# Slot tables by matrix products, expert rows accumulated in DRAM, and modulation rows in four column tiles, in a hybrid attention and mixture-of-experts layer

## The edit

The modulation rows' products take 32 columns of `silu(c)`, and four consecutive products go to the four column tiles (partitions 0, 32, 64 and 96 of one PSUM bank); VectorE copies the bank and one product with a selection matrix adds the four parts into all partitions. The token and the gate of each slot are computed by products of one-hot matrices (position in block, block) and stay in SBUF; a slot without a token gets a row of 128 added ones behind the tokens. The gates divided by `ALPHA` scale a block's rows at its eviction, and GpSimd adds them to `x1_dram` with an accumulating scatter in place of the store; a first such scatter adds zeros to 16 spare rows. The zeroing of `y_dram` is gone. The last stage loads all eight tiles of `x1_dram` into buffers of their own, and norms each without gathers, with `EPS / ALPHA**2`.

```diff
+            ch.link(dve.memset(sel[:, :], 0.0))
+            for q in range(4):
+                dve.memset(sel[32 * q:32 * q + 1, :], 1.0).then_inc(a2["bc_rdy"], 1)
             for k in range(KD):
-                ins = dve.tensor_copy(sbc[:, k, :], silu_c[:, k, 0:1].broadcast_to([P, P]))
+                ins = dve.tensor_copy(sbc[:, k, :], silu_c[:, k, 0:1].broadcast_to([P, 32]))
...
+            def row_parts(n):
+
+                dve.wait_ge(a2["row_mm"], 2 * n + 2)
+                if n >= 2:
+                    dve.wait_ge(a2["row_sel"], n - 1)
+                dve.tensor_copy(rpart[:, n % 2, :], ps[:, n % 2, :]).then_inc(a2["row_cp"], 1)
+
             def row(n):
-                dve.wait_ge(a2["row_mm"], 2 * n + 2)
+                dve.wait_ge(a2["row_sel"], n + 1)
                 m = (mrow[:, n // 2, :] if n < 6 else g2t[:, :])[:, (n % 2) * 512:(n % 2 + 1) * 512]
                 dve.tensor_tensor(m, m, ps[:, n % 2, :], ALU.add).then_inc(a2["row_out"], 1)
 
...
-                    row(k // (KD // EARLY))
+                    row_parts(k // (KD // EARLY))
+            for n in range(EARLY):
+                row(n)
...
                 if u in ROW_SLOTS:
-                    row(EARLY + ROW_SLOTS.index(u))
+                    row_parts(EARLY + ROW_SLOTS.index(u))
+                if u - 1 in ROW_SLOTS:
+                    row(EARLY + ROW_SLOTS.index(u - 1))
...
-                    mm = pe.matmul(ps[:, n % 2, :], sbc[:, k, :], ring[:, i % 2, (k % 4) * 512:(k % 4 + 1) * 512],
-                                   start=(k == 0), stop=(k == KD - 1))
+                    q = 32 * (k % 4)
+                    mm = pe.matmul(ps[q:q + 32, n % 2, :], sbc[:, k, :], ring[:, i % 2, (k % 4) * 512:(k % 4 + 1) * 512],
+                                   start=(k < 4), stop=(k >= 4))
                     if k % 4 == 3:
                         mm.then_inc(a2["row_mm"], 1)
+
+            def row_sum(n):
+
+                pe.wait_ge(a2["row_cp"], n + 1)
+                pe.matmul(ps[:, n % 2, :], sel[:, :], rpart[:, n % 2, :], start=True, stop=True).then_inc(a2["row_sel"], 1)
 
...
-            sp.dma_start(rows_dram.rearrange("(p n) o -> p (n o)", p=P), zrow[:, :]).then_inc(a3["z_out"], 16)
+            sp.dma_start(h_dram[S:S + P, :], zeros[:, :]).then_inc(a3["pad_out"], 16)
+            sp.dma_start(x1_dram[S:S + P, :], zeros[:, :]).then_inc(a3["pad_out"], 16)
...
-                for b in range(MINBLK + 2 * t, min(MINBLK + 2 * t + 2, NBLK + 1)):
-                    sp.dma_start(y_dram[b * BLK:(b + 1) * BLK, :], zeros[:, :]).then_inc(a3["y_zero"], 16)
...
-            pool.wait_ge(a3["z_out"], 16)
-            pool.wait_ge(a3["dest_d"], 1)
-            pool.wait_ge(a3["z_in"], 2)
-            for t in range(ST):
-                for c in range(2):
-                    pool.indirect_dma_start(rows_dram, bass.IndirectOffsetOnAxis(ap=dest[:, c, t:t + 1], axis=0), tokid[:, t:t + 1], None)\
-                        .then_inc(a3["scat"], 16)
-            pool.wait_ge(a3["scat"], 16 * 2 * ST)
...
+            ch.link(dve.tensor_copy(dest[:, :, :], rsm[:, 5:7, :]))
+            dve.tensor_scalar(dpos[:, :, :], dest[:, :, :], P - 1, None, ALU.bitwise_and)
+            ch.link(dve.tensor_scalar(dblk[:, :, :], dest[:, :, :], 7, None, ALU.arith_shift_right))
+            ch.link(dve.tensor_tensor(at_blk[:, :, :], dblk[:, :, :].rearrange("p c t -> p (c t)").unsqueeze(2).broadcast_to([P, 2 * ST, NSB]),
+                                      slotc[:, P:P + NSB].unsqueeze(1).broadcast_to([P, 2 * ST, NSB]), ALU.is_equal))
+            for c in range(2):
+                dve.tensor_tensor(blk_tok[:, c * ST:(c + 1) * ST, :], at_blk[:, c * ST:(c + 1) * ST, :],
+                                  slotc[:, P + NSB:P + NSB + ST].unsqueeze(2).broadcast_to([P, ST, NSB]), ALU.mult).then_inc(a3["tokb_d"], 1)
+            for q in range(4):
+                rows = slice(4 * q, 4 * q + 4)
+                dve.tensor_tensor(at_pos[:, rows, :], dpos[:, :, :].rearrange("p c t -> p (c t)")[:, rows].unsqueeze(2).broadcast_to([P, 4, P]),
+                                  slotc[:, 0:P].unsqueeze(1).broadcast_to([P, 4, P]), ALU.is_equal).then_inc(a3["pos_d"], 1)
...
-            ch.link(dve.tensor_copy(dest[:, 0, :], rsm[:, 5, :]))
-            dve.tensor_copy(dest[:, 1, :], rsm[:, 6, :]).then_inc(a3["dest_d"], 1)
+            dve.tensor_tensor(blk_gate[:, :, :], at_blk[:, :, :], gates[:, :, :].rearrange("p c t -> p (c t)").unsqueeze(2).broadcast_to([P, 2 * ST, NSB]),
+                              ALU.mult).then_inc(a3["gateb_d"], 1)
+
+            dve.wait_ge(a3["slot_mm"], 1)
+            ch.link(dve.tensor_scalar(pad_tok[:, :], ps[:, 5, 0:NSB], 0.0, slotc[:, P + NSB + ST:P + NSB + ST + 1], ALU.is_equal, ALU.mult))
+            ch.link(dve.scalar_tensor_tensor(out=slot_tok[:, :], in0=ps[:, 5, 0:NSB], scalar=-1.0, in1=pad_tok[:, :], op0=ALU.add, op1=ALU.add))
+            dve.wait_ge(a3["slot_mm"], 2)
+            ch.link(dve.tensor_scalar(slot_gate[:, :], ps[:, 3, 0:NSB], 1.0 / ALPHA, None, ALU.mult))
...
+            pe.wait_ge(a3["tokb_d"], 2)
+            for i in range(2 * ST):
+                if i % 4 == 0:
+                    pe.wait_ge(a3["pos_d"], i // 4 + 1)
+                mm = pe.matmul(ps[:, 5, 0:NSB], at_pos[:, i, :], blk_tok[:, i, :], start=(i == 0), stop=(i == 2 * ST - 1))
+            mm.then_inc(a3["slot_mm"], 1)
+            pe.wait_ge(a3["gateb_d"], 1)
+            for i in range(2 * ST):
+                mm = pe.matmul(ps[:, 3, 0:NSB], at_pos[:, i, :], blk_gate[:, i, :], start=(i == 0), stop=(i == 2 * ST - 1))
+            mm.then_inc(a3["slot_mm"], 1)
...
-            def store(b):
-
-                sp.wait_ge(a4["y_ev4"], b + 2)
-                sp.dma_start(y_dram[bass.ds(b * BLK, BLK), :], ys[:, :]).then_inc(a4["y_free"], 16)
-
-            sp.dma_start(row_all[:, :], rows_dram.rearrange("(b p) o -> p (b o)", p=P), allow_slow_non_contiguous=True).then_inc(a4["c4_in"], 16)
...
-                pool.tensor_copy(row_ix[:, 0:1], row_all[:, bass.ds(b, 1)] if not isinstance(b, int) else row_all[:, b:b + 1]).then_inc(a4["ix_d"], 1)
+                pool.tensor_copy(row_ix[:, 0:1], slot_tok[:, bass.ds(b, 1)] if not isinstance(b, int) else slot_tok[:, b:b + 1]).then_inc(a4["ix_d"], 1)
                 wait_apart(pool, a4["ix_d"], b + 1, passed)
                 pool.indirect_dma_start(xg[:, :], None, h_dram, bass.IndirectOffsetOnAxis(ap=row_ix[:, 0:1], axis=0)).then_inc(a4["xg_in"], 16)
 
-            pool.wait_ge(a4["c4_in"], 32)
+            def add_rows(b):
+
+                wait_apart(pool, a4["y_ev4"], b + 2, passed)
+                pool.tensor_copy(row_ix[:, 1:2], slot_tok[:, bass.ds(b, 1)]).then_inc(a4["sx_d"], 1)
+                wait_apart(pool, a4["sx_d"], b + 2, passed)
+                pool.indirect_dma_start(x1_dram, bass.IndirectOffsetOnAxis(ap=row_ix[:, 1:2], axis=0), ys[:, :], None, compute_op=ALU.add)\
+                    .then_inc(a4["y_free"], 16)
+
+            def add_nothing():
+
+                pool.wait_ge(a4["y_ev4"], 1)
+                pool.tensor_copy(row_ix[:, 1:2], slot_tok[:, NBLK:NBLK + 1]).then_inc(a4["sx_d"], 1)
+                pool.wait_ge(a4["sx_d"], 1)
+                pool.indirect_dma_start(x1_dram, bass.IndirectOffsetOnAxis(ap=row_ix[0:16, 1:2], axis=0), ys[0:16, :], None, compute_op=ALU.add)\
+                    .then_inc(a4["y_free"], 16)
+
             gather(0)
+            add_nothing()
             wait_apart(pool, a4["turn_mm"], x_turn(0), passed)
             gather(1)
             last = last_block(pool)
...
                 with pool.If(b < last + 1):
                     wait_apart(pool, a4["turn_mm"], x_turn(b), passed)
                     gather(b + 1)
+                    add_rows(b - 1)
+            add_rows(last)
+            wait_apart(pool, a4["y_free"], last * 16 + 32, passed)
...
-                dve.tensor_tensor(ys[:, :].rearrange("p (a b) -> p a b", a=2), ps[:, 5:7, :], g2row[:, :].rearrange("p (a b) -> p a b", a=2), ALU.mult)\
+                dve.scalar_tensor_tensor(out=ys[:, :].rearrange("p (a b) -> p a b", a=2), in0=ps[:, 5:7, :], scalar=slot_gate[:, bass.ds(b, 1)],
+                                         in1=g2row[:, :].rearrange("p (a b) -> p a b", a=2), op0=ALU.mult, op1=ALU.mult)\
                     .then_inc(a4["y_ev4"], 1)
 
...
-            dve.memset(tok4[:, 0:1], 0.0).then_inc(a4["y_ev4"], 1)
-            dve.memset(tok4[:, 1:2], 0.0).then_inc(a4["y_free"], 16)
+            dve.memset(tok4[:, 0:1], 0.0)
+            dve.memset(ys[:, :], 0.0).then_inc(a4["y_ev4"], 1)
...
-        yg = sb("yg", [P, 3, 2, D], F32, p5)
-        x1t = sb("x1t", [P, 3, D], F32, p5)
-        r5 = sb("r5", [P, 2, D], F32, p5)
-        o5 = sb("o5", [P, 2, D], F32, p5)
+        z5 = sb("z5", [P, ST, D], F32, p5)
+        r5 = sb("r5", [P, ST, D], F32, p5)
         ln2 = sb("ln2", [P, 2, D], F32, p5)
-        st5 = sb("st5", [P, 2, 16], F32, p5)
```

(179 more changed lines are left out.)

7 lines of the change are left out of this document (1 added, 6 removed).

## The computation

```python
mod_l = (silu_c @ ada_w[li] + ada_b[li])[:, None, :]
sh1, sc1, g1, sh2, sc2, g2 = jnp.split(mod_l, 6, axis=-1)
y_l, _ = token_mixer(x * (1.0 + sc1) + sh1, ...)      # LRU, GQA and differential attention, output projection
x = layer_norm(DEEPNORM_ALPHA * x + g1 * y_l, ln1_g[li], ln1_b[li])
h_l = x * (1.0 + sc2) + sh2
f_l = moe_ffn(h_l.reshape(bsz * s, d), router_w, router_b, exp_w_gate[li], exp_w_up[li], exp_w_down[li])
x = layer_norm(DEEPNORM_ALPHA * x + g2 * f_l, ln2_g[li], ln2_b[li])

def moe_ffn(h, ...):
    experts, gates = route(h, router_w, router_b)          # top 2 of the best group
    ...                                                    # dest: slot of each (token, choice), sorted by expert, padded to 128
    row_tok = jnp.zeros((n_rows,), jnp.int32).at[dest].set(flat_tok[order])
    row_gate = jnp.zeros((n_rows,), h.dtype).at[dest].set(flat_g[order])
    xs = h[row_tok].reshape(n_blk, MOE_BLOCK, d)
    def expert_block(args):
        xb, e = args
        return (jax.nn.silu(xb @ w_gate[e]) * (xb @ w_up[e])) @ w_down[e]
    ys = lax.map(expert_block, (xs, blk_expert)).reshape(n_rows, d)
    return jnp.zeros_like(h).at[row_tok].add(ys * row_gate[:, None])
```

## Where the time went without the edit

| | before |
|---|---|
| median of 3 runs | 1786.09 us (1784.34 to 1789.55) |
| profiled execution | 1787.58 us, span 1785.7 us |
| PE busy | 1479.9 us (83%) |
| DVE busy | 1105.0 us (62%) |
| ACT busy | 794.6 us (44%) |
| POOL busy | 394.5 us (22%) |
| 310 to 410 us, modulation rows and first maxima | DMA 101 to 362 GB/s |
| 1230 to 1270 us, end of the router and change of stage | PE busy 0.00 us, POOL 15.58 us, clock 0.50 |
| 1310 to 1700 us, expert loop | PE busy 380.91 of 390 us, DVE 253.15, ACT 198.81, POOL 25.89, clock 0.98, DMA share 0.66, 254 GB/s |
| 1700 to 1786 us, last stage | PE 2.02, DVE 46.59, ACT 21.35, POOL 45.24 us |
| y_dram<-ys, 22 stores of 512 KB | 7.3 us to landing (median) |
| xg<-h_dram, 23 gathers | 7.2 us to landing (median) |

### One profiled run, no edit

How to read it: one execution, slowest core, us unless ns; L and a number is a source line. 1 busy time by engine, 2 the same in 40 slices (tenths; PEclk the granted TensorE clock), 3 DMA queues, 4 the chain that set the end, 5 groups by cost and what they waited for, 6 DMA issues and landing times. The chain is left out here.

```text
span 1785.7 us, 22068 instructions
## 1 busy us (share of the span) xinstructions
PE 1479.9 (83%) x6212; PEld 1011.9 (57%) x6212; DVE 1105.0 (62%) x1678; ACT 794.6 (44%) x1195; POOL 394.5 (22%) x324
## 2 busy tenths in 40 slices
PE   7898899699999999999889949981089999999810
PEld 1675577244555555555545527871078888888600
DVE  0748762325666666698998844554254366789636
ACT  0455631203555555577767731110243245678422
POOL 0321220102222222233323212322210000000036
PEclk9999899898999999999999979895599999999955
DMA  7311111852000000010010013430545358899455
GB/s 301 117 60 43 58 51 34 314 194 64 14 14 14 11 4 13 14 28 14 14 27 0 1 54 118 165 142 24 192 162 200 153 202 335 311 380 413 156 217 194
DMA packets 95134, 215.17 MB, mean 120 GB/s; under 512 B 48864, under 2 KB 51808, under 8 KB 82912
## 3 DMA queue, kind: packets, MB, share of 16 engines
q1 hardware_dynamic: 87856, 189.74, 29.3%
q0 software_dynamic: 6128, 20.46, 3.2%
q10 hardware_dynamic: 1088, 4.19, 0.6%
HBM read 176.21 MB, written 38.17 MB: 120 GB/s over the span
## 5 line engine op out<-in xcount | busy, mean ns | idle before, releaser
L760 ACT ACTIVATE pH<-pT 128x512 fp32r<-128x512 f32 x320 | 201.5, 630 | 163.6 <-PE ps L999 158.2
L816 DVE TENSOR_REDUCE MX<-ps 128x1 f32<-128x512 f32 (+1 forms) x384 | 213.6, 598 | 70.7 <-PE ps L956 70.4
L754 ACT ACTIVATE pT<-ps 128x512 f32<-128x512 f32 x320 | 188.1, 588 | 98.8 <-PE ps L983 58.0
L605 DVE TENSOR_TENSOR pL<-pT,pH 128x512 fp32r<-128x512 f32 x240 | 169.7, 708 | 54.6 <-ACT pH L760 52.9
L605 POOL TENSOR_TENSOR pL<-pT,pH 128x512 fp32r<-128x512 f32 x80 | 106.1, 1326 | 307.1 <-ACT pH L760 307.1
L953 PE MATMUL ps<-K,Q 128*128 128x512 f32 (+3 forms) x384 | 149.2, 427 | 3.0
L999 PE MATMUL ps<-pL,Vh 128*65 128x512 f32 x320 | 132.8, 415 | 22.8 <-DVE pL L605 16.5
L1406 DVE TENSOR_TENSOR wlo<-wraw,whi 128x1024 fp32r<-128x1024 f32 x112 | 133.6, 1226 | 26.8 <-ACT whi L1491 21.2
L1624 PE MATMUL ps<-whi,xTh 128*128 128x512 f32 x352 | 140.9, 400 | 4.7 <-DVE xTl L1555 4.7
L1624 PE MATMUL ps<-wlo,xTh 128*128 128x512 f32 x352 | 138.7, 394 | 0.0
L1624 PE MATMUL ps<-whi,xTl 128*128 128x512 f32 x352 | 138.4, 393 | 0.0
(11 more groups left out here) (267 smaller groups left out, 2927.3 us busy)
## 6 DMA issues: line engine op xcount, KB each, us to landing
wraw<-in_wexp SPq DMA_DIRECT2D x84, 1024.0 KB, 7.7
ring<-in_ada_w SPq DMA_DIRECT2D x16, 1024.0 KB, 5.0
y_dram<-ys SPq DMA_DIRECT2D x22, 512.0 KB, 7.3
wraw<-in_w_in SPq DMA_DIRECT2D x32, 256.0 KB, 3.9
y_dram<-zeros SPq DMA_DIRECT2D x16, 512.0 KB, 5.4
adar<-in_ada_w SPq DMA_DIRECT2D x2, 3072.0 KB, 18.1
xraw<-in_xT SPq DMA_DIRECT2D x4, 1280.0 KB, 20.8
kr<-k_dram SPq DMA_DIRECT2D x16, 320.0 KB, 3.5
```

The costliest lines, as they stand in the source:

```text
L605: eng.tensor_tensor(pL[:, u % 2, :], pT[:, u % 2, :], pH[:, u % 2, :].bitcast(F32), ALU.subtract).then_inc(a2[name], 1)
L754: act.activation(pT[:, u % 2, :], ps[:, u % 2, :], ACT.Exp, scale=kind.scale).then_inc(a2["exp_d"], 1)
L760: act.activation(pH[:, u % 2, :], pT[:, u % 2, :], ACT.Copy).then_inc(a2["phi_d"], 1)
L816: dve.tensor_reduce(MX3[:, j, b:b + 1], ps[:, 4 + b, 0:n], AX.X, ALU.max, negate=True).then_inc(a2["max_red"], 1)
```

## Expected

No single bound was named for the whole kernel: 55 us off together (modulation rows 20, router's end 15, last stage 24, less 4 for the last add) against 45 us back in the expert loop gave 10 us off, 1776 us, range 1738 to 1832.

## Timing with the edit

New time over old: 1.0389, so slower.

The changed kernel takes 1855.12 us (median of 4 runs, 1852.44 to 1860.96), the kernel before 1785.73 us: ratio 1.0389, 95% interval 1.0359 to 1.042. It is 69 us slower, and outside the range of the prediction.

What follows compares the result with a forecast made beforehand.

Steps and rivals of the forecast that it cites:

- The column tiles: Modulation rows: four overlapping column tiles shrink products from 76 to about 25 us, plus eight 0.6 us selections; 20 us off.
- The router's end: End of the router: scatters and table reload give way to VectorE operations and 32 small products; 15 us off.
- The last stage: Last stage: no gathers, GpSimd's 3.3 us multiply per tile sets the pace; about 54 us instead of 79, 24 us off.
- The last add: Last accumulating scatter: costs perhaps 4 us more than the store.
- The expert loop: Expert stage: the gather queues behind the previous block's add, thus behind its eviction; about 2.1 us per turn, 45 us back.
- the term of 2.1 us per turn: Expert loop: cost per turn if the add in front makes the gather land after 8.5 to 9 us; 45 us back.
- the strongest way to the other side: Expert loop: gather lands 11 us after issue, TensorE idles 4.6 us per block, 97 us; 1828 us, no separate chance given.
- first step: Expert loop: with the old 7.2 us landing, rows arrive at 1520.3, wanted at 1519.5; about 0.8 us per turn, 17 us.
- second step: Expert loop: the add ahead in the queue probably makes the gather's landing 8.5 to 9 us; about 2.1 us per turn.

## Review

### Why the prediction was wrong

The prediction was 1776 us, a gain of 10 us with an even chance of being faster; the kernel took 1855.12 us against 1785.73. The main cause is one order on GpSimd: the gather of the next expert block's rows was put behind the accumulating scatter of the finished block, and that scatter waits for its eviction. Where the gather alone was moved ahead again and every add kept, the kernel took 1741.5 us, 2.6% under the kernel before and 114 us under the changed one. In what follows the gather fetches the rows of a block, the turn is TensorE's transpose of these rows, the eviction is VectorE's scaled copy of a block's product, and the add is the accumulating scatter that brings it to DRAM.

**The column tiles: the overlap was right, the gain too high.** It was expected that the modulation products overlap and save 20 us. The part alone saved 12.6 us (1772.75 against 1785.36 us). PE's busy time on these products fell from 65.2 to 22.2 us, a factor of 2.9. The Trainium skill, "TensorE: Matmul & The Clock Gate", Part 3, gives 2.38 times for three column tiles of 32. The trace is in line with it, at 2.9 times for four. The prediction took 128 products and 76 us; the trace has 64 products, each in two records, and the records overlap, so that 65.2 us were to be had and not 76. Of the 43.0 us saved, most went back in three places. The eight selections were priced at 0.6 us each, but each is two records as well; they took 11.4 us. PE waited 11.5 us for VectorE's copies ahead of them. And it waited 27.8 us for the ring's loads instead of 20.7. With the part alone its granted clock was 0.59 and 0.70 between 330 and 370 us, where it had been 0.83 and 1.00; what this costs by itself was not separated.

**The router's end: right.** 15 us were expected to go, and 15.2 went: from the mask products to the next stage it is 26.0 us instead of 41.3. The two sets of products that compute each slot's token and gate take 7 us each at the clock of 0.50.

**The last stage: right in its sum.** 54 us were expected, 53.3 measured, 78.3 before. The split was different. GpSimd's multiply takes 2.35 us instead of the 3.3 us assumed from the old stage, but it does not set the pace: GpSimd waits for ScalarE's normed rows ahead of most multiplies, and tiles follow each other at 3.6 us, (1847.0 - 1821.8) / 7. The eight tile loads and the gains' load behind them had landed 15.2 us after the stage's first load (1816.7 less 1801.5), where about 16 were expected.

**The last add: too low.** 4 us more than the store were expected. From the last eviction to the first load of the last stage it is 13.2 us instead of 5.2, so 8 us.

**The expert loop: the step that failed, by its size.** The prediction saw that the gather queues behind the add and hence behind the eviction, and priced it at 2.1 us for each of 21 turns, 45 us, with 4.6 us and 1828 us as the strongest way to the other side. Measured are 5.63 us per block (23.19 less 17.56), 118 us. The mechanism was right; the term of 2.1 us per turn was too small by a factor of 2.7. Three more kernels split the 5.63 us into four parts:

- The place behind the eviction, alone: 0.63 us per block. With the kernel before changed only in this, the time was 1795.06 us, 10 us more.
- GpSimd's time for the scatter, about 2 us: 1.98 us per block. With 2 us of other GpSimd work between eviction and gather, and no scatter there, the time was 1837.74 us, 42.7 us more than without it.
- The rest of what a plain scatter does there: 0.63 us per block (20.80 with a plain scatter, 20.17 with the delay). In both the gather is issued 4.4 to 5.0 us after the eviction's start, so this is hardly GpSimd's time; but the two kernels differ in more than the scatter, and the part is a difference, not a cause that a run shows.
- The accumulate in place of a plain write: 2.39 us per block, 50 us. With a plain scatter the kernel took 1805.68 us, in a single run. The gather's issue comes 5.1 or 6.1 us after the eviction's start instead of 4.5 or 5.0, and the gather behind an accumulate lands 9.2 us after its issue instead of 6.8 (medians).

The prediction's first step, that the place behind the eviction and GpSimd's time just use up the slack, is the sum of the first two parts: it said 0.8 us per turn, and they measure 2.61 us. It had this from a landing of 7.2 us. That is a median of 23 landings between 4.2 and 9.6 us; in the kernel before, the gather whose arrival the prediction works out, issued at 1504.17 us with three 1 MB loads of weights beside it, landed after 9.0 us. It also had the gather issued 4.5 us after the eviction's start, where the changed kernel needs 5.1 or 6.1 us, because the accumulate's issue takes 1.6 to 1.96 us and the copy of the next index behind it up to 1.39 us instead of 0.18. Its second step, a landing of 8.5 to 9 us behind the add, is close to the new median of 9.2 us, but the median hides two kinds of block again: 8.7 to 12.3 us in the 12 blocks with weight loads beside the gather, 4.5 to 5.3 us in the 8 without. Where no weights were loaded, the add in front cost the gather little (4.3 to 4.8 us behind a plain scatter), so what made it late was the add together with the weight loads.

What the sum left out altogether is the clock. It counted only waiting time. TensorE's wait for gathered rows is 95.4 us, 11.7 of them ahead of the stage's first rows, so 84 us in the loop or 4.0 us per block: near the 4.6 us of the strongest way to the other side, whose 1828 us left out the clock too. Most of the rest of the 118 us is TensorE working slowly: after the long waits its clock is granted at 0.50 (6.5 us of wait in the block traced at 1501 us), and the turn and nearly half of the down products run at that level. Over the stage the turns took 37.1 instead of 24.7 us and the down products 236.1 (81.8 + 77.4 + 76.9) instead of 210.1 us, 38 us together. This falls into the worst place, because the down products end in the eviction that the next gather waits for: in that block, turn to eviction takes 9.7 us, and 6.65 us in the same block of the kernel before, and these 3 us go round the loop again.

So the period of a block stopped being TensorE's work (17.56 us) and became the length of a ring: eviction to add 2.5, add to gather 3.6, gather to rows 9.4, rows to eviction 9.7, together 25.2 us in that block; the mean is 23.19 us. The Trainium skill, "DMA: Bandwidth & Descriptors", section "SWDGE vs HWDGE vs iDMA", says that an accumulate during a DMA can only be issued from GpSimd. No run here tries another engine; by that rule the add stays in GpSimd's program, where the gathers are issued, and the order within that program is what is left to choose.

The claim that the accumulate's traffic slows the loop in whatever order is refuted: in the kernel with the gather ahead the same 22 adds run at a DMA share of 0.73, and the loop's period is 17.51 us against 17.56.

### What to carry to other kernels

When work is added to an engine that issues prefetches in the order of its program, write down for each prefetch the last event that it now waits for, and add up the whole ring from there to the same event one turn later (waits, issue time, landing, compute at the low clock), with the landing that the prefetch has beside the other loads of that moment and not with its median over the kernel; if the ring is longer than the busiest engine's turn, the ring sets the time. Issue the prefetch first and let the write-back lag by one block: here that order alone was worth 114 us, and turned a loss of 3.9% into a gain of 2.6%. Price a long wait of TensorE with what follows it at half the clock, above all where the products behind the wait feed the event that ends the next wait.

### What the runs showed of the hardware

- An indirect scatter of 128 rows of 4 KB (one expert block) landed in 4.0 us as a copy and in 7.0 us with an add, both medians under the loop's other traffic; its issue took GpSimd 1.00 and 1.60 us, and a gather issued right behind it landed after 6.8 and 9.2 us. In the kernel with the gather ahead the adds landed after 9.1 us.
- What lengthened the gather was above all the weight loads beside it: behind an add it landed after 4.5 to 5.3 us in the 8 blocks without them and after 8.7 to 12.3 us in the 12 blocks with 2.3 to 2.8 MB of them within 10 us; behind a plain scatter after 4.3 to 4.8 and 6.7 to 10.8 us.
- After a wait of 6.5 us TensorE's granted clock was at 0.50, and it was back at 1.00 about 6 us after it had begun to work again; 128x512 records lasted 0.63 us in between and 0.39 us afterwards (block at 1501 us of the changed kernel).
- GpSimd's 128x1024 fp32 multiply lasted 2.35 us in the new last stage and 3.30 us in the old one. What slowed it there was not tried; in the old stage a VectorE operation with two operands in SBUF (1749.80 us, 1.22 us long) was running when the multiply of 3.30 us started at 1749.93.
- The gain of the column tiles differs between executions, and the granted clock with it. In the profiled execution of the kernel with the gather ahead, the clock was 0.51 between 370 and 390 us, where the changed kernel had 1.00 with the same code, and the score products started at 417.0 us instead of 406.0. Its runs spread from 1736.8 to 1749.33 us. What decides the clock there stays open.
